# First two weight stripes after a norm run row by row, residual shifts moved earlier, in a two-layer fp32 transformer step

**Profile.** The page is one execution under the profiler, slowest core; times in us unless marked ns, Lnnn a source line. Parts: engine busy times, 40 slices in busy tenths (PEclk is TensorE's granted clock), DMA queues, the critical chain, the costliest instruction groups (busy, mean ns, idle before and its releaser), DMA issues.

```text
span 1884.2 us, 35011 instructions
## 1 busy us (share of the span) xinstructions
PE 1772.8 (94%) x13058; PEld 1591.7 (84%) x13058; DVE 1023.2 (54%) x1536; ACT 694.6 (37%) x1271; POOL 401.2 (21%) x644
## 2 busy tenths in 40 slices
PE   8999989999999998997888898898979899999997
PEld 8999888999999998996555666575659899999997
DVE  3356577545554445225888663645646745545445
ACT  3222224333332223214777644443442433333223
POOL 0006235000000222010000344444526200000114
PEclk9999799999999999996999999998989999999999
DMA  6221022222222323250000287857742222222322
GB/s 258 89 68 57 34 108 71 99 81 88 89 89 86 92 74 124 89 185 12 1 1 1 71 295 229 295 187 264 250 150 79 72 89 89 89 88 83 91 84 77
DMA packets 90926, 206.19 MB, mean 109 GB/s; under 512 B 13353, under 2 KB 52810, under 8 KB 90066
## 3 DMA queue, kind: packets, MB, share of 16 engines
q1 hardware_dynamic: 73026, 145.00, 23.5%
q0 software_dynamic: 16800, 54.76, 8.5%
q10 hardware_dynamic: 1008, 5.16, 0.7%
HBM read 188.10 MB, written 16.76 MB: 109 GB/s over the span
## 4 chain that ended last, share of the span: by engine, by line
PE 80%; DVE 11%; ACT 3%; issue 3%; DMA 2%; SPq 1%; DVEq 0%; ACTq 0%; POOL 0%; POOLq 0%
PE ps L1384 53%; PE ps L1399 5%; PE ps L748 3%; PE ps L749 3%; PE ps L860 2%; PE ps L678 2%; PE ps L692 2%; PE ps L751 2%; PE ps L752 1%; DVE rest L1095 1%; DVE piece_parts L1914 1%; DVE slots L2139 1%; DMA slots<-in_slc_v 1%; SPq L532 1%; DVE x_parts L2147 1%
## 5 line engine op out<-in xcount | busy, mean ns | idle before, releaser
L1384 PE MATMUL ps<-x_parts,piece_parts 128*128 128x272 f32 x5952 | 754.7, 290 | 8.4 <-DVE x_parts L1928 8.2
L1384 PEld LDWEIGHTS ps<-x_parts,piece_parts 128*128 128x128 f32 x5952 | 750.9, 190 | 11.4 <-DVE piece_parts L1914 8.2
L1914 DVE TENSOR_TENSOR piece_parts<-ring,piece_parts 128x1024 fp32r<-128x1024 f32 (+1 forms) x200 | 256.1, 1286 | 246.5 <-ACT piece_parts L1682 242.3
L1682 ACT ACTIVATE piece_parts<-ring 128x1024 fp32r<-128x1024 f32 (+1 forms) x200 | 205.8, 1032 | 163.7 <-DMA ring<-in_w_down 98.9
L1384 PE MATMUL ps<-big_parts,piece_parts 128*128 128x272 f32 x1568 | 250.8, 292 | 6.4 <-DVE big_parts L1248 6.4
L1384 PEld LDWEIGHTS ps<-big_parts,piece_parts 128*128 128x128 f32 x1568 | 219.0, 192 | 8.5 <-issue 8.1
L962 ACT ACTIVATE chunk_hi<-slots 128x512 fp32r<-128x512 f32 x128 | 78.8, 627 | 155.1 <-PE ps L751 155.0
L1134 DVE TENSOR_TENSOR slots_low<-slots,chunk_hi 128x512 fp32r<-128x512 f32 x128 | 86.3, 690 | 67.4 <-ACT chunk_hi L962 67.1
L1384 PE MATMUL ps<-hidden_parts,piece_parts 128*128 128x272 f32 x592 | 122.2, 288 | 0.0
L748 PE MATMUL ps<-chunk_hi,x_parts 128*128 128x512 f32 x256 | 104.0, 406 | 3.0 <-ACT chunk_hi L962 2.8
L2389 POOL COPY slots<-slots 128x2 f32 (+1 forms) x44 | 9.3, 211 | 448.3 <-ACT slots L1873 448.3
(11 more groups left out here) (324 smaller groups left out, 2410.7 us busy)
## 6 DMA issues: line engine op xcount, KB each, us to landing
ring<-in_w_up SPq DMA_DIRECT2D x88, 512.0 KB, 3.4
ring<-in_w_in SPq DMA_DIRECT2D x48, 512.0 KB, 3.4
ring<-in_w_down SPq DMA_DIRECT2D x32, 512.0 KB, 3.5
slots<-in_cmp_k SPq DMA_DIRECT2D x128, 128.0 KB, 4.7
slots<-in_cmp_v POOLq DMA_DIRECT2D x128, 128.0 KB, 2.6
slots<-in_slc_k SPq DMA_DIRECT2D x128, 128.0 KB, 3.1
slots<-in_slc_v POOLq DMA_DIRECT2D x96, 128.0 KB, 4.5
ring<-in_w_out SPq DMA_DIRECT2D x16, 512.0 KB, 3.4
```

Source lines behind the costliest of these rows:

```text
L1384: mm = pe.matmul(ps[:, 2 * psum_set + h, 0:HT], split[slot][w_part][:, k * 128:(k + 1) * 128], rhs(k)[v_part][:, TOK[h]], start=start and ...
L1682: act.activation(split[s][0][:, 0:size], raw[s][:, 0:size], ACT.Copy).then_inc(w_hi, 1)
L1914: ve.tensor_tensor(split[s][1][:, 0:size], raw[s][:, 0:size], as_f32(split[s][0][:, 0:size]), ALU.subtract).then_inc(w_lo, 1)
```

**Timings so far.**

| | before |
|---|---|
| time, median of 3 | 1889.65 us (1879.89 to 1889.66) |
| profiled execution, its own time / its span | 1885.79 / 1884.2 us |
| PE busy | 1772.8 us, 94% |
| VectorE busy | 1023.2 us, 54% |
| ScalarE busy | 694.6 us, 37% |
| GpSimd busy | 401.2 us, 21% |
| mean granted TensorE clock | 0.969 of full |

**Computes.**

```python
xp = layer_norm(ALPHA * xp + mix_p, ln_mix_g[layer], ln_mix_b[layer])
f_p, h_p = conv_ffn(xp, hist, w_up, conv_w, conv_b, w_down)   # gelu(conv(x @ a)) * (x @ gate) @ w_down
xp = layer_norm(ALPHA * xp + f_p, ln_ffn_g[layer], ln_ffn_b[layer])
```

**Patch.** In the first four stripes of the product after norms 0, 1 and 2, stripes 0 and 1 now run together, row by row (six matmuls for each row instead of three), then stripes 2 and 3, in each half. The first half waits for both weight pieces and both banks ahead of its first matmul, and the matmuls for the second half's mean and variance come after six rows instead of four. The residual shifts of rows 2 to 7 come within the full stripes (three rows, two, one) instead of one behind each piece. The next product's pieces 1, 2 and 3 are split earlier on ScalarE and VectorE, some adds and scalings change places, and GpSimd's program is unchanged.

```diff
@@ -1403,18 +1403,33 @@
 
             def halves_first(name, r, rhs):
 
+                def part(s, h, k):
+                    for w_part, v_part in ((0, 0), (0, 1), (1, 0)):
+                        mm = pe.matmul(ps[:, 2 * s + h, 0:HT], split[s][w_part][:, k * 128:(k + 1) * 128], rhs(k)[v_part][:, TOK[h]],
+                                       start=k == 0 and w_part + v_part == 0, stop=k == KC - 1 and w_part == 1)
+                    return mm
+
                 for h in range(2):
-                    pe.wait_ge(half_added, halves_added(r, h, FULL[r] if h == 0 else KC - 1))
-                    for s in range(4):
+                    if h:
+                        pe.wait_ge(half_added, halves_added(r, 1, KC - 1))
+                    else:
+                        pe.wait_ge(half_added, halves_added(r, 1, 5) if FULL[r] == 4 else halves_added(r, 0, KC - 1))
+                        for s in range(2):
+                            pe.wait_ge(w_lo, PB[name] + (s + 1))
+                            pe.wait_ge(freed[s], SB[name])
+                    for k in range(KC):
+                        if h == 0 and k == 6:
+                            norm_sums(r, 1)
+                        pe.wait_ge(ln_x, rows_at(r, h, k))
+                        for s in range(2):
+                            mm = part(s, h, k)
+                            if h and k == KC - 1:
+                                mm.then_inc(pieces, 1)
+                    for s in range(2, 4):
                         if h == 0:
                             pe.wait_ge(w_lo, PB[name] + (s + 1))
-                            if s < 2:
-                                pe.wait_ge(freed[s], SB[name])
-                            if s == 1:
-                                pe.wait_ge(half_added, halves_added(r, 1, 5) if FULL[r] == 4 else halves_added(r, 0, 7))
-                        ready = (lambda k: pe.wait_ge(ln_x, rows_at(r, h, k))) if s == 0 else None
-                        between = (lambda: norm_sums(r, 1)) if h == 0 and s == 0 else None
-                        mm = half_stripe(2 * s + h, s, KC, rhs, h, True, True, ready, between)
+                        for k in range(KC):
+                            mm = part(s, h, k)
                         if h:
                             mm.then_inc(pieces, 1)
 
@@ -1835,23 +1850,21 @@
                 moments(0)
                 deviation(0)
                 square(full, 1)
-                out_high(0, 0)
+                out_high(0, 0, 1)
                 if full == 4:
                     square(5, 1)
-                out_high(0, 1)
                 next_high(0)
                 out_high(0, 2, 3)
                 if full == 4:
                     square(6, 1)
-                out_high(0, 4, 5)
+                next_high(1)
+                out_high(0, 4, 5, 6)
                 square(7, 1)
-                next_high(1)
-                out_high(0, 6)
+                out_high(0, 7)
                 next_high(2)
-                out_high(0, 7)
+                next_high(3)
                 moments(1)
                 deviation(1)
-                next_high(3)
                 out_high(1, *range(KC))
 
             def ffn(layer):
@@ -2168,17 +2181,14 @@
                         ve.wait_ge(ln_first, 2 * r + 2)
                         for k in range(2):
                             ve.tensor_tensor(y[:, k, :], y[:, k, :], shift, ALU.subtract).then_inc(ln_z01, 1)
-                        shifted(2)
-                        shifted(3)
-                    if m >= 2:
-                        shifted(m + 2)
+                    if 1 <= m < 4:
+                        for k in ((2, 3, 4), (5, 6), (7,))[m - 1]:
+                            shifted(k)
                 if full == 4:
                     lo(*next_piece(name, 4))
                     add(4, 0)
-                    shifted(6)
                     lo(*next_piece(name, 5))
                     add(5, 0)
-                    shifted(7)
                     add(6, 0)
                     add(7, 0)
                 else:
@@ -2192,10 +2202,10 @@
                 add(full, 1)
                 inverse(0)
                 scaled(0, 0)
+                scaled(0, 1)
+                out_low(0, 0)
                 if full == 4:
                     add(5, 1)
-                scaled(0, 1)
-                out_low(0, 0)
                 scaled(0, 2)
                 out_low(0, 1)
                 next_low(0)
@@ -2205,25 +2215,24 @@
                     add(6, 1)
                 scaled(0, 4)
                 out_low(0, 3)
+                next_low(1)
                 scaled(0, 5)
                 out_low(0, 4)
-                add(7, 1)
                 scaled(0, 6)
                 out_low(0, 5)
+                add(7, 1)
                 scaled(0, 7)
                 out_low(0, 6)
                 out_low(0, 7)
-                next_low(1)
+                next_low(2)
+                next_low(3)
                 variance(1)
-                next_low(2)
                 inverse(1)
-                for m in range(KC + 1):
+                scaled(1, 0)
+                for m in range(1, KC + 1):
                     if m < KC:
                         scaled(1, m)
-                    if m:
-                        out_low(1, m - 1)
-                    if m == 2:
-                        next_low(3)
+                    out_low(1, m - 1)
 
             def ffn(layer):
                 name = f"up{layer}"
```

**Estimate beforehand.** VectorE's work was taken to set the end behind norms 0 to 2, with TensorE's 15.2 us of gaps the most to win. The terms 1.5 + 1.5 + 0 + 3 = +6 us gave 1895 us, between 1881 and 1905.

**After the run.** Run time went up by 0.82%.

The changed kernel takes 1901.16 us (median of 5, 1897.46 to 1904.91) against 1887.26 us for the kernel before in the same series (1879.89 to 1889.66): ratio 1.0082, 95% interval 1.0059 to 1.0106. It is slower by about 14 us.

The account below looks back on a forecast made before the run.

Parts of the forecast that it names:

- the four terms of the sum: +1.5 us on norm 0, +1.5 on norm 1, 0 on norm 2, about +3 us ahead of norm 0 for shifts.
- Within 0.5%: The whole kernel's time stays within 0.5%: chance 0.62, against 0.13 for faster and 0.25 for slower.
- The row-wise pairs win nothing, since VectorE's last row sets the end: Half-wise stripes behind norms 0 to 2: pairing leaves VectorE's work as long; TensorE's 15.2 us of gaps cap any win.
- Row 1 to 2 us later, since the first half waits for two pieces, which also delays the mean: Behind norm 0: last normed row 1 to 2 us later; TensorE idles an estimated 4 us for two split pieces.
- Stripe 0 ends with stripe 1, so the wait hidden inside the halves returns at the loop's start: Behind the half-wise stripes: stripe 0 ends about 3 us later, with stripe 1, so the loop's start shows the wait.
- +1.5, +1.5 and 0 us for the three norms: Losses expected from the paired stripes: +1.5 us on norm 0, +1.5 us on norm 1, 0 on norm 2.
- +3 us for the moved shifts: Ahead of norm 0: two rows' shifts more precede the second half stripe's piece and one the last, about +3 us.

**Why the prediction was right in its direction and too small.**

The main cause: the matmuls that make the second half's mean and variance were put behind six paired rows. VectorE then stands still 2.6, 2.3 and 2.8 us for them in the three norms, the last row of the second half comes 2.2 to 2.4 us later (counted from the first half's variance), and TensorE, out of work, waits for the next loop's first weight piece and restarts at the lower clock. With these matmuls after two rows instead, and nothing else moved, the kernel took 1889.0 us, a ratio of 1.0019 (1.0009 to 1.0029) to the kernel before, where the change as made had 1.0082 (1.0059 to 1.0106).

- **1895 us was forecast, within 1881 to 1905; 1901.16 us was measured.** A forecast loss of 6 us was in truth about 14 us. The range held by its width: by the two traces the four terms of the sum came to 10.1 us, the clock, which the sum left out, added 5.0 us, and 1.8 us came back elsewhere. "Within 0.5%" was held likeliest, and the loss of 0.82% was given one chance in four.
- **"The row-wise pairs win nothing, since VectorE's last row sets the end": right.** TensorE's gaps in the first four stripes behind the three norms grew from 15.2 to 27.1 us. With the second half unpaired, the mean early and the shifts put back, the pair in the first half and the new order of VectorE and ScalarE around it gave 0.9988 (0.9971 to 1.0004), no gain that can be told from zero.
- **"Row 1 to 2 us later, since the first half waits for two pieces, which also delays the mean": right in kind, too small.** The last row came 2.2 to 2.4 us later. Of the two reasons the mean was the one that cost: with the mean after two rows TensorE still waited 5.0 us for the two pieces, and the last row came 33.1 us after the first variance, against 33.7 us in the kernel before and 35.9 us in the changed one.
- **"Stripe 0 ends with stripe 1, so the wait hidden inside the halves returns at the loop's start": the wait is there, 3.2, 6.6 and 3.5 us, but this is not what costs.** Behind norm 0 the loop began 2.3 us later after the first variance, of which the last row's delay is 2.2 us. With the second half unpaired the kernel stayed at 1.0073 (1.0048 to 1.0097): the up-projection's first piece waits for the first hidden row, and that for a history load issued behind the last normed row, which then met slot 0's refill and landed after 4.5 us instead of 2.7 us. With the mean early, unpairing cut the waits behind norms 0 and 2 from 1.3 us to 0.4 and 0.3 us, and the time did not change (1.0019 and 1.0015).
- **+1.5, +1.5 and 0 us for the three norms: mis-sized.** They measured +2.3, +4.5 and +1.4 us. Norm 1 is the largest because the next product's first piece is loaded from memory behind the late rows, and that load took 10.3 us instead of 6.5 us. It went out 0.9 us behind a 2 MB load of GpSimd's instead of 2.7 us (first the kernel before, then the changed one):

```profile
730.23 0.56 POOL L1255 DMA_DIRECT2D big<-in_w  x1 [6.54 <-DVE x_parts L2147]
732.90 6.51 DMA ring<-in_w_in
```

```profile
737.85 0.56 POOL L1255 DMA_DIRECT2D big<-in_w  x1 [5.41 <-DVE x_parts L2160]
738.78 10.32 DMA ring<-in_w_in
```

The 0 for norm 2 had no reason given. Before, the piece was ready there 1.3 us ahead of TensorE, and the 2.4 us by which the last row came later used that up.
- **What the sum left out: the clock.** The loops after the three gaps took 1.5, 1.9 and 1.6 us longer, 5.0 us in all, since TensorE was granted 0.50 (1.2 GHz) in their first microseconds after standing still. The Trainium skill, "TensorE: Matmul & The Clock Gate", Part 1, says that the throttled state is the default and that activity releases it; the trace agrees, with 0.50 at 337.5 to 339.2 us behind the gap and 0.98 from 339.2 us on. The restart does not follow from the gap's length: with the second half unpaired, two loops began behind 2.75 us at a granted 1.00 and lost nothing; with TensorE's old order one began behind 2.69 us at 0.50 and lost 1.5 us.
- **+3 us for the moved shifts: right in kind, a little large.** 1.9 us. With the shifts put back alone the stretch ahead of norm 0 took 30.0 us again instead of 31.9 us. TensorE waits there for VectorE: 2.09 and 1.38 us in the run with the mean after two rows, whose clock stayed at 1.00 there, against 0.94 and 0.63 us before.

VectorE's and ScalarE's new order is not free either: with TensorE's order as before and all else changed, the kernel still took 1.0026 (1.0013 to 1.0039). The shifts' 1.9 us are in that, and the loops behind norms 0 and 1 began 1.2 and 1.7 us later after the first variance (2.0 us earlier behind norm 2), though the last row came no later than before: the loads in front of them landed later, 4.4 us instead of 2.6 us and 10.4 us instead of 6.5 us. No run separates these from the rest of the new order.

**What to carry to other kernels.**

When a short job of one engine starts another engine's long chain, here a mean of eight matmuls that 272 tokens' worth of scaling waits for, its place in the order mattered more here than the order of the bulk around it: issue it as soon as its own inputs are there. Look up, in the trace before, how much slack that job had: VectorE reached the second variance without waiting, and 4 us of delay turned that into a wait of 2.6 us. Then price each new gap of TensorE twice, as idle time and as the slower matmuls that may follow it, and ask which loads the new order lets go out side by side.

**What the runs showed of the hardware.**

- TensorE lost 1.5 to 1.9 us in each of the three loops that it entered after a gap of 3.2 to 6.6 us; in the first window behind the gap of norm 0, 8 matmuls were done in 1.74 us where the kernel before did 14. Behind shorter gaps the loss came in one run and not in another: 1.5 us behind 2.69 us with TensorE's old order, nothing behind 2.75 us with the second half unpaired.
- A load of 176 KB issued by GpSimd landed after 2.7 us where a 512 KB refill, issued by SyncE, went out 0.6 us behind it, and after 4.4 and 4.5 us in two runs where the refill went out 0.2 us behind it. The Trainium skill, "DMA: Bandwidth & Descriptors", section "Queues, rings and completion order", says that each DMA engine serves the queues that have work in turn, packet by packet; the lengthening by 1.8 us agrees with that, and no run here separates it from other causes.
- A 512 KB weight piece, issued by SyncE behind norm 1, took 9.3 to 10.4 us in the six kernels where it went out 0.6 to 1.4 us behind GpSimd's 2 MB load, and 6.5 and 7.2 us in the two where it went out 2.7 and 3.4 us behind.
